# Dilated attention: runs of four jobs' output products, six buffers of turned probabilities, results copied in pairs

**Profile.** The page is one execution under the profiler, slowest core; times in us unless marked ns, Lnnn a source line. Parts: engine busy times, 40 slices in busy tenths (PEclk is TensorE's granted clock), DMA queues, the critical chain, the costliest instruction groups (busy, mean ns, idle before and its releaser), DMA issues. The chain is left out here.

```text
span 5413.6 us, 109648 instructions
## 1 busy us (share of the span) xinstructions
PE 5046.7 (93%) x36030; PEld 4371.9 (81%) x36031; DVE 3841.7 (71%) x6531; ACT 2904.1 (54%) x4721; POOL 1285.4 (24%) x1184
## 2 busy tenths in 40 slices
PE   8999999999989997969999958998999997999994
PEld 6989798988989996858888847888888886888883
DVE  6778887687766667776886847876555556866887
ACT  3343444344378885555665634442788213645765
POOL 2111020000011110044554532210100003543655
PEclk9999999999999998979999979999999997999997
DMA  6776765355499996578998856654655436987997
GB/s 213 217 205 210 205 211 173 119 168 129 133 313 318 315 305 195 181 282 298 311 349 260 309 163 219 217 184 134 214 162 162 135 127 229 333 261 232 369 327 253
DMA packets 755209, 1237.10 MB, mean 229 GB/s; under 512 B 111838, under 2 KB 407277, under 8 KB 754828
## 3 DMA queue, kind: packets, MB, share of 16 engines
q1 hardware_dynamic: 630108, 877.59, 49.8%
q0 software_dynamic: 75312, 286.28, 17.0%
q10 hardware_dynamic: 49408, 68.17, 3.8%
HBM read 917.08 MB, written 333.67 MB: 231 GB/s over the span
## 5 line engine op out<-in xcount | busy, mean ns | idle before, releaser
L622 PE MATMUL qa_ps_out<-qa_x_hi,qa_w_hi 128*128 128x512 f32 x1344 | 529.3, 394 | 22.8 <-DVE qa_w_lo L784 12.9
L622 PE MATMUL qa_ps_out<-qa_x_lo,qa_w_hi 128*128 128x512 f32 x1344 | 525.0, 391 | 0.0
L622 PE MATMUL qa_ps_out<-qa_x_hi,qa_w_lo 128*128 128x512 f32 x1344 | 524.9, 391 | 0.0
L668 ACT ACTIVATE qa_w_hi<-qa_w_whole 128x1024 fp32r<-128x1024 f32 x180 | 191.2, 1062 | 429.5 <-PE qa_ps_out L622 223.9
L622 PE MATMUL qa_ps_out<-qa_w_hi,qa_x_hi 128*128 128x256 f32 x1344 | 381.4, 284 | 0.0
L622 PE MATMUL qa_ps_out<-qa_w_hi,qa_x_lo 128*128 128x256 f32 x1344 | 380.4, 283 | 0.0
L622 PE MATMUL qa_ps_out<-qa_w_lo,qa_x_hi 128*128 128x256 f32 x1344 | 380.3, 283 | 0.0
L1336 ACT ACTIVATE da_prob<-da_minus_s,da_rows 128x256 f32<-128x256 f32 (+1 forms) x768 | 317.7, 464 | 41.9 <-DVE da_rows L1304 41.9
L1304 DVE CUSTOM_DVE_ANT_0 da_minus_s<-da_ps_s,da_bias 128x256 f32<-128x256 f32 (+1 forms) x768 | 259.8, 375 | 90.5 <-PE da_ps_s L1235 81.3
L622 PEld LDWEIGHTS qa_ps_out<-qa_x_hi,qa_w_hi 128*128 128x128 f32 x1344 | 253.5, 189 | 80.7 <-DVE qa_w_lo L784 17.5
L2915 DVE CUSTOM_DVE_ANT_0 ga_minus_s<-ga_ps_s,ga_bias 128x512 f32<-128x512 f32 (+1 forms) x256 | 185.4, 725 | 175.4 <-PE ga_ps_s L2837 163.9
(11 more groups left out here) (526 smaller groups left out, 15365.4 us busy)
## 6 DMA issues: line engine op xcount, KB each, us to landing
a_ex_w_raw<-w SPq DMA_DIRECT2D x128, 1024.0 KB, 10.2
b_ex_w_raw<-w SPq DMA_DIRECT2D x128, 1024.0 KB, 10.2
qa_w_raw<-w_qkv_a SPq DMA_DIRECT2D x144, 512.0 KB, 4.8
a_ex_w_raw<-w POOLq DMA_DIRECT2D x66, 1024.0 KB, 8.5
b_ex_w_raw<-w POOLq DMA_DIRECT2D x66, 1024.0 KB, 8.3
da_q_cross<-qT SPq DMA_DIRECT2D x48, 1024.0 KB, 7.7
da_k_parts<-kT SPq DMA_DIRECT2D x48, 1024.0 KB, 10.2
a_in_o<-o SPq DMA_DIRECT2D x16, 1584.0 KB, 8.1
```

What stands on the lines that cost most here:

```text
L622: done = pe.matmul(out, stationary, moving, start=(k == 0 and i == 0), stop=(k == KH - 1 and i == 2))
L668: act.activation(w_hi[:, p % W_RING], src, ACT.Copy).then_inc(w_hi_done, 1)
```

**Old kernel.**

- time, median of 3: 5428.47 us (5426.96 to 5434.37)
- the profiled execution: 5415.57 us, span 5413.6 us
- TensorE busy (matmul): 5046.7 us, 93%
- VectorE busy: 3841.7 us, 71%
- ScalarE busy: 2904.1 us, 54%
- dilated attention, output products: first at 1508.1 us, last at 2035.9 us
- its exponentials (line 1336), all 768: 317.7 us busy
- its output products (line 1265), all 5120: 192.6 us busy

**Reference program.**

```python
def _dilated_branch(q, k, v, window, dilation, t5_table):
    ...
    s = jnp.einsum('bgnqhd,bgnkhd->bgnhqk', qs, ks).astype(jnp.float32) + bias
    s = jnp.where(mask[:, None], s, NEG_INF)
    lse = jax.nn.logsumexp(s, axis=-1)
    p = jnp.exp(s - lse[..., None]).astype(v.dtype)
    o = jnp.einsum('bgnhqk,bgnkhd->bgnqhd', p, vs)
    ...
    return o, lse

def dilated_mixer(x, w_qkv, w_o, t5_table):
    ...
    wts = jax.nn.softmax(jnp.stack(lses, 0), axis=0)
    o = jnp.einsum('gbsh,gbshd->bshd', wts, jnp.stack(outs, 0).astype(jnp.float32))
    return o.astype(x.dtype).reshape(B, S, N_HEADS_A * HEAD_DIM) @ w_o
```

**Modification.** Output products are taken in runs of four jobs, j-2 to j+1, after the four blocks of transposes and scores of jobs j to j+3. `probT` has six buffers. The results of two neighbouring jobs lie side by side in one PSUM bank of `ps_o`, and VectorE copies both at once, two such pairs after every fourth job. Stores are issued two jobs later. The keys of groups 1 and 2 lie in a tile without padding; those of group 0 have a padded tile of their own.

```diff
@@ -1051,7 +1051,7 @@
 
     def of_class(keys, classes, r):
 
-        return keys[:, REACH:REACH + SEQ].rearrange("p (h r i) -> p r h i", h=SEQ // HALF, r=classes)[:, r]
+        return keys.rearrange("p (h r i) -> p r h i", h=SEQ // HALF, r=classes)[:, r]
 
     for t in range(SEQ_TILES):
         col = 0 if t == 0 else 2 * KEYS if t == SEQ_TILES - 1 else KEYS
@@ -1065,7 +1065,7 @@
         jobs.append(dict(g=2, t=t, nk=P, bias=5 * KEYS, chunk=V0[2] + t,
                          q=bass.ts(t, P), k=lambda x, t=t: of_class(x, 8, t)))
     JOBS = len(jobs)
-    LATER = 5
+    TURNED, RUN, LEAD = 6, 4, 2
 
     with ExitStack() as ctx:
         def sb(name, shape, dt=F32):
@@ -1075,12 +1075,17 @@
 
         q_top = sb("q_top", [P, N_DIL, 2, SEQ])
         q_cross = sb("q_cross", [P, N_DIL, 2, SEQ])
-        k_parts = sb("k_parts", [P, N_DIL, 2, K_PAD])
+        k_wide = sb("k_wide", [P, 2, K_PAD])
+        k_parts = sb("k_parts", [P, N_DIL - 1, 2, SEQ])
+
+        def keys_of(g):
+            return k_parts[:, g - 1] if g else k_wide[:]
+
         v_two = merge.o[:].rearrange("p s (c n) -> p s c n", n=V_COLS)
         bias = sb("bias", [P, 2, 2, B_COLS])
         minus_s = sb("minus_s", [P, 3, 2, KEYS])
         prob = sb("prob", [P, 2, 2, KEYS])
-        probT = sb("probT", [P, 4, 4, P])
+        probT = sb("probT", [P, TURNED, 4, P])
         rows = sb("rows", [P, 2, JOBS, OROW])
         ps_s = ctx.enter_context(nc.psum_tensor("da_ps_s", [P, 4, 2, KEYS], F32))
         ps_t = ctx.enter_context(nc.psum_tensor("da_ps_t", [P, 2, 4, P], F32))
@@ -1112,7 +1117,7 @@
                 hp, s = units[u]
                 q, k = (x[s * N_DIL + g, 2 * hp:2 * hp + 2].rearrange("h a c t -> (a c) h t")
                         for x in (scratch.qT, scratch.kT))
-                return [(q_cross[:, g], q), (k_parts[:, g, :, REACH:REACH + SEQ], k)]
+                return [(q_cross[:, g], q), (keys_of(g) if g else k_wide[:, :, REACH:REACH + SEQ], k)]
 
             def top_rows(g, head):
 
@@ -1194,7 +1199,7 @@
             def _(pool):
 
                 for i, (pad, value) in enumerate((
-                        (k_parts[:, 0, :, 0:REACH], 0.0), (k_parts[:, 0, :, REACH + SEQ:K_PAD], 0.0),
+                        (k_wide[:, :, 0:REACH], 0.0), (k_wide[:, :, REACH + SEQ:K_PAD], 0.0),
                         (v_two[0:HD, :, 0, :], 0.0), (v_two[HD:P, :, SEQ_TILES, :], 0.0),
                         (v_two[:, :, :, 0:1], 1.0), (v_two[:, :, :, V_COLS - 1:V_COLS], 1.0))):
                     if i:
@@ -1229,7 +1234,7 @@
 
                         pe.wait_ge(biased, 2 * (j - 4) + 2)
                     for head in range(2):
-                        keys = job["k"](k_parts[:, g, head, :]).bitcast(F32R)
+                        keys = job["k"](keys_of(g)[:, head]).bitcast(F32R)
                         out = ps_s[:, j % 4, head, 0:job["nk"]]
                         pe.matmul(out, q_cross[:, g, head, job["q"]].bitcast(F32R), keys, start=True, stop=False)
                         done = pe.matmul(out, q_top[:, g, head, job["q"]].bitcast(F32R), keys, start=False, stop=True)
@@ -1253,32 +1258,33 @@
                     pe.wait_ge(turned_sb, j + 1)
                     if n == 0:
                         pe.wait_ge(v_loaded[u % 2], 16 * N_V * (u // 2 + 1))
-                    if j >= 2:
-
-                        pe.wait_ge(placed, j - 1)
+                    pair = j // 2
+                    if pair >= 2:
+
+                        pe.wait_ge(placed, pair - 1)
                     nc_ = job["nk"] // P
                     for head in range(2):
                         own = slice((HD + 1) * head, (HD + 1) * head + HD + 1)
+                        to = slice(LOW * (j % 2) + own.start, LOW * (j % 2) + own.stop)
                         for c in range(nc_):
                             for side in range(2):
                                 rows_of = bass.ts(side, HD)
-                                done = pe.matmul(ps_o[rows_of, j % 2, own], probT[:, j % 4, head * nc_ + c, rows_of],
+                                done = pe.matmul(ps_o[rows_of, pair % 2, to], probT[:, j % TURNED, head * nc_ + c, rows_of],
                                                  v_two[:, u % 2, job["chunk"] + c, own], start=(c == 0),
                                                  stop=(c == nc_ - 1), tile_position=(0, HD * side))
                     done.then_inc(summed, 1)
 
                 for j in range(3):
                     scores(j)
-                for j in range(0, ALL, 2):
-                    for i in (j, j + 1):
+                for j in range(0, ALL, RUN):
+                    for i in range(j, j + RUN):
                         transposes(i)
                         if i + 3 < ALL:
                             scores(i + 3)
-                    if j >= 2:
-                        outputs(j - 2)
-                        outputs(j - 1)
-                outputs(ALL - 2)
-                outputs(ALL - 1)
+                    for i in range(max(j - LEAD, 0), j + RUN - LEAD):
+                        outputs(i)
+                for i in range(ALL - LEAD, ALL):
+                    outputs(i)
 
             @block.vector
             def _(dve):
@@ -1306,23 +1312,26 @@
                             bias[:, hp % 2, head, col:col + nk], -1.0, BIG, ALU.add, ALU.min,
                             rows[:, s, n, LOW + head:LOW + head + 1]).then_inc(biased, 1)
 
-                def place(j):
-                    u, n, job = work[j]
-                    dve.wait_ge(summed, j + 1)
-                    dve.tensor_copy(rows[:, u % 2, n, 0:LOW], ps_o[:, j % 2, 0:LOW]).then_inc(placed, 1)
+                def place(pair):
+                    u, n, job = work[2 * pair]
+                    dve.wait_ge(summed, 2 * pair + 2)
+                    dve.tensor_copy(rows[:, u % 2, n:n + 2, 0:LOW],
+                                    ps_o[:, pair % 2, 0:2 * LOW].rearrange("p (a n) -> p a n", a=2)).then_inc(placed, 1)
 
                 for j in range(ALL):
                     add_bias(j)
-                    if j >= LATER:
-                        place(j - LATER)
-                for j in range(ALL - LATER, ALL):
-                    place(j)
+                    if j % RUN == 2 and j >= RUN + 2:
+                        pair = j // 2 - 3
+                        for i in range(max(pair - 1, 0), pair + 1):
+                            place(i)
+                for pair in range(ALL // 2 - 3, ALL // 2):
+                    place(pair)
 
             @block.scalar
             def _(act):
                 def store(u, g):
 
-                    act.wait_ge(placed, u * JOBS + (g + 1) * SEQ_TILES)
+                    act.wait_ge(placed, (u * JOBS + (g + 1) * SEQ_TILES) // 2)
                     for dst, src in out_rows(u, g):
                         act.dma_start(dst, src).then_inc(stored[u % 2], 16)
 
@@ -1340,11 +1349,11 @@
                 def copy(j):
                     u, n, job = work[j]
                     act.wait_ge(turned, j + 1)
-                    if j >= 4:
-
-                        act.wait_ge(summed, j - 3)
+                    if j >= TURNED:
+
+                        act.wait_ge(summed, j - TURNED + 1)
                     m = 2 * job["nk"] // P
-                    act.activation(probT[:, j % 4, 0:m, :], ps_t[:, j % 2, 0:m, :], ACT.Copy
+                    act.activation(probT[:, j % TURNED, 0:m, :], ps_t[:, j % 2, 0:m, :], ACT.Copy
                                    ).then_inc(turned_sb, 1)
 
                 for j in range(ALL):
@@ -1352,8 +1361,8 @@
                     if j >= 1:
                         copy(j - 1)
 
-                    if j >= SEQ_TILES + 5 and (j - 5) % SEQ_TILES == 0:
-                        store(*divmod((j - 5) // SEQ_TILES - 1, N_DIL))
+                    if j >= SEQ_TILES + 7 and (j - 7) % SEQ_TILES == 0:
+                        store(*divmod((j - 7) // SEQ_TILES - 1, N_DIL))
                 copy(ALL - 1)
                 store(len(units) - 1, N_DIL - 1)
                 for i in range(2):
```

**Predicted.** TensorE, busy 100 of 100 us, was taken to set the pace, with ScalarE at 87. Costs of 64 x 0.55 = 35 us and 3 us over the time before gave 5465 us, range 5440 to 5485.

**After the run.** The kernel now needs 0.53% more time.

| | before | after |
|---|---|---|
| time, median | 5428.02 us (5426.96 to 5434.37, 6 runs) | 5457.82 us (5452.97 to 5461.37, 6 runs) |
| ratio | | 1.0053, 95% interval 1.004 to 1.0066 |
| the profiled execution, its span | 5413.6 us | 5459.4 us |
| first to last output product | 1508.1 to 2035.9: 527.8 us | 1513.0 to 2069.7: 556.7 us |

The change makes the kernel 29.8 us slower, and the stretch of the output products is 28.9 us longer. The spans of the two profiled executions differ by more, 45.8 us, since that of before lies 12 us under the median of its runs and that of the changed kernel 4 us over its own; what differs outside the stretch is not laid to the change.

The account below looks back on a forecast made before the run.

Parts of the forecast that it names:

- ScalarE's chain: Dilated-key attention, 256 keys: ScalarE's copies and exponentials delay the fourth transposes to about 3.5 us instead of 2.79, TensorE waiting 0.7.
- The price of a switch: TensorE entering and leaving the output products: about 0.16 us each; halving runs from 192 to 96 takes away 15 us.
- two terms: Attention over dilated keys: 35 us for 64 runs with 256 keys, 3 for 32 with 128; products themselves not cheaper.
- VectorE's joint copy saves nothing: VectorE's copy of two output-product results at once: claimed to save nothing, since VectorE isn't the limit.
- The way to the other side: TensorE's transposes hardly wait, ScalarE's chain being shorter; 15 us of switches saved, giving 5414 us; faster had chance 0.13.

**Why the prediction was right.**

**The main cause.** The changed order takes four blocks of transposes and scores in a row. With two buffers of probabilities the exponentials of a job can begin only after the transposes of two jobs earlier, and on ScalarE they stand behind a copy; so two of every four blocks, the third and the fourth, find their exponentials unfinished. TensorE's weight loads waited 48.8 us for exponentials in the changed kernel and 3.5 before, which is more than the saved switches to the products and back return. A third buffer of probabilities, with ScalarE and the scores one job further ahead, took these waits to 1.3 us and the kernel from 5457.8 to 5410.4, with the long runs kept. Short runs with everything else of the change kept gave 5432.9. Whether the buffer alone, without ScalarE's new order, would have done it was not tried.

**ScalarE's chain: right in mechanism and size.** The prediction joined it from the timeline of the kernel before: copy at 0.70, exponentials at 1.19, copy at 1.99, exponentials at 2.48 to 3.38, fourth transposes at about 3.5. The changed kernel has 0.69, 1.18, 1.98, 2.46 to 3.36, and 3.42. The wait in a cycle was put at 0.7, all in front of the fourth transposes; it is 0.66 by the idle weight loads, 0.30 of it already in front of the third. The sum is the same, since the fourth transposes start when the chain lets them.

**The price of a switch: too small by half.** A switch is the passage of TensorE into a run of output products and out of it. The prediction counted only what the blocks beside the products pay, 0.16 us, and took the products of four jobs as twice those of two, 2 x 1.08 = 2.16. They take 2.02, so 0.14 of each run belongs to the run and not to the products, and a switch costs 0.30 where nothing waits: with the third buffer a cycle of four jobs with 256 keys fell from 6.12 us to 5.82. In the changed kernel such a cycle took 6.49 us and not the forecast 6.67.

**The sum: two terms too small, on opposite sides.** The forecast added 35 us for the 64 cycles of jobs with 256 keys, 3 us, an estimate, for the 32 with 128 keys, and nothing for products that cost less. From start to start, the blocks of transposes and scores grew by 37.6 us in the 64 cycles and by 5.8 in the 32, and the products of all 96 runs shrank by 15.0 (180.3 to 165.3): 28.4 us and not 38. The products account for the time of 5458 in place of the forecast 5465; the dearer blocks hid a part of that error.

**VectorE's joint copy saves nothing: right, as far as tried.** With short runs, joint copies, six buffers and the new key tiles the kernel took 5432.9 us, 1.001 of before, interval 1.0 to 1.0019. The joint copy was not tried alone. It takes 427 ns against 2 x 291, but TensorE's products waited for VectorE's copies only 0.3 us in all before the change. Nor does VectorE delay the exponentials by placing results behind the long run: with the scores a job earlier and the placing a job later the time stayed at 5456.3.

**The way to the other side.** The prediction gave 5414 us, should the transposes hardly wait. They wait in the change as it is; with the waits taken away the long runs did give 5410.4. That the two lie so close is partly chance: 5414 counts 96 switches at 0.16 us, while a switch was worth 0.30 in undisturbed cycles and part of that was lost elsewhere.

Settled only in part is where the rest of the switches' gain went once the waits for exponentials were gone. With the third buffer, long runs beat short ones by 12.7 us, where 96 x 0.30 = 29 were to be had; 7.5 us of the difference is new idle time of TensorE. The first of a unit's six cycles gains nothing (5.68 us against 5.65), its fourth transposes waiting for ScalarE's copy of turned probabilities, and the single cycles that are longer than their kind lose some 9 us more, from no cause that was found. It was not tried which of the third buffer, ScalarE's order and the earlier scores is needed for how much of the gain; the earlier scores alone gave none.

**What to carry to other kernels.**

Grouping one kind of matmul also groups the others: where those feed on another engine step by step, the buffers between the two have to be counted against the length of the run, or the gain can be paid back as waits, as it was here. The turned probabilities, behind the copy, got two buffers more, but the buffer that the chain hung on lay in front of the transposes. Before such a change, lay the feeding engine's chain out from one cycle's starts in the timeline: here that gave the start of the fourth transposes, and so the new wait, to within 0.1 us.

**What the runs showed of the hardware.**

TensorE counted as busy 100 of 100 us before the change, and yet 0.30 us of every four jobs with 256 keys could be saved without taking away a matmul (a cycle of 6.12 us before, 5.82 with long runs and the third buffer). With the third buffer, the same matmuls were busy 515.75 us in short runs and 497.26 in long ones. The transposes and scores use the array as 128*128 and the products as 128*64 in the traces' rows, and each passage between the two shows in three places: the first transposes after the products take 0.66 us instead of 0.60, the products start 0.10 later behind the last scores than the next transposes would, and they take 0.14 longer than their number accounts for. The first of these is no mark of the passage alone: in the changed kernel transposes that had waited for ScalarE, with no products before them, took 0.66 us too (1731.39 and 1732.67).

The Trainium skill, "TensorEngine Tiling (Array Packing)", Tiling Modes, Key Properties, says that changing the tiling mode drains TensorE. The traces agree that a passage costs time, 0.30 us for one run of products, in and out; that it is a drain they do not show.
